# First stage of a two-block network kernel: another order of activations, loads and modulation tiles, and products of constants on TensorE

### Which function is being tuned?

```python
def rmsnorm(x, g):
    xf = x.astype(jnp.float32)
    y = xf * lax.rsqrt(jnp.mean(xf * xf, axis=-1, keepdims=True) + EPS)
    return (y * g.astype(jnp.float32)).astype(x.dtype)
def modulate(h, shift, scale):
    return h * (1.0 + scale[:, None, :]) + shift[:, None, :]
...
        mod_lat = jnp.split(jax.nn.silu(c) @ w_ada[l] + b_ada[l], 6, axis=-1)
        mod_ctx = jnp.split(jax.nn.silu(c_ctx)[None, :] @ w_ada[l] + b_ada[l], 6, axis=-1)
        sh1, sc1, gt1, sh2, sc2, gt2 = mod_lat
...
        pl = project(modulate(rmsnorm(x, g_mix[l]), sh1, sc1), w_in[l], w_dec_up[l], b_dec[l])
        pc = project(modulate(rmsnorm(ctx, g_mix[l]), sh1c, sc1c), w_in[l], w_dec_up[l], b_dec[l])
```

### What does the change do?

ScalarE's activation of the conditions waits for two of the constants instead of all, and a second weight unit is rounded before the Ln of the norm. TensorE multiplies a tile of ones by itself 10 times as soon as it is there, 2 times after each of the first three sums of squares and 8 times after the fourth, into a bank that nothing reads at that time; the first mod_sums moves behind the squares. The wait for the vector of constants (vec) moves from the head of VectorE's program to the first use. SyncE's order of loads becomes unit 0, unit 1, ada 0, 1, 2, unit 2, ada 3, unit 3, in place of unit and ada by turns. The places of mod_sums and mod_turn between the products, and of turn_in and modulation on VectorE, are set anew, and so are the roundings of weight units 1 to 3 and of w_decay on ScalarE.

```diff
--- before.py
+++ after.py
@@ -290,9 +290,16 @@
                     sp.wait_ge(S["row_sums"], k - 3)
                 sp.dma_start(ada1_w[k % 4][:, :, :], dram["w_ada_first"][k]).then_inc(S[f"ada_full{k % 4}"], 16)
 
-            for s in range(4):
+            def unit(s):
                 sp_unit(sp, s, 0, dram["w_qkv"][0, s])
-                ada(s)
+
+            unit(0)
+            unit(1)
+            for k in range(3):
+                ada(k)
+            unit(2)
+            ada(3)
+            unit(3)
             sp.dma_start(dd_raw[:, :], dram["w_decay"]).then_inc(S["dd_in"], 16)
             for k in range(4, KC):
                 ada(k)
@@ -589,7 +596,13 @@
             mm.then_inc(S["row_turned"], 1)
 
         def pe_start(pe):
-            pe.wait_ge(S["const_ready"], 1)
+            def keep_clock(n):
+
+                for i in range(n):
+                    pe.matmul(ps[:, 6, 0:P], ones[:, :], ones[:, :], start=True, stop=True)
+
+            pe.wait_ge(S["const_step"], 3)
+            keep_clock(10)
 
             def mod_sums(k):
 
@@ -656,22 +669,34 @@
             for i in range(4):
                 pe.wait_ge(S["norm_pair"], i + 1)
                 pe.matmul(ps[:, 4, :], ones[:, :], sq0[2 * i][:, :], start=(i == 0), stop=(i == 3)).then_inc(S["sq0_mm"], 1)
-                if i == 2:
-                    mod_sums(0)
+                keep_clock(2 if i < 3 else 8)
+            pe.wait_ge(S["const_ready"], 1)
             for k in (0, 1):
+                mod_sums(k)
                 mod_turn(k)
-                mod_sums(k + 1)
-            for k in range(KC - 2):
-                work = stage(k)
-                if k:
-                    mod_sums(k + 2)
-                if k == 0:
-                    mod_turn(2)
-                    pairs(work)
-                else:
-                    pairs(work[:1])
-                    mod_turn(k + 2)
-                    pairs(work[1:])
+            mod_sums(2)
+            pairs(stage(0))
+            mod_turn(2)
+            pairs(stage(1))
+            mod_sums(3)
+            pairs(stage(2)[:2])
+            mod_turn(3)
+            pairs(stage(2)[2:])
+            mod_sums(4)
+            pairs(stage(3)[:1])
+            mod_turn(4)
+            pairs(stage(3)[1:])
+            mod_sums(5)
+            pairs(stage(4)[:1])
+            mod_turn(5)
+            pairs(stage(4)[1:4])
+            mod_sums(6)
+            pairs(stage(4)[4:6])
+            mod_turn(6)
+            pairs(stage(4)[6:])
+            mod_sums(7)
+            pairs(stage(5))
+            mod_turn(7)
             pairs(stage(6))
             pairs(stage(7)[:1])
             pe.wait_ge(S["row_copied"], KC - 1)
@@ -1231,14 +1256,16 @@
 
         def act_start(act):
             act.wait_ge(S["small_in"], 16)
-            act.wait_ge(S["const_ready"], 1)
+            act.wait_ge(S["const_step"], 2)
             act.activation(cond_pad[:, :, 0:2], cond_col[:, :, :], ACT.Silu).then_inc(S["cond_ready"], 1)
             for k in range(KC):
                 if k % 2 == 0:
                     act.wait_ge(S[f"x_in{k // 2}"], 16)
                 act.activation(sq0[k][:, :], x_all[:, k, 0:T], ACT.Square, scale=ROOT).then_inc(S["norm_sq"], 1)
             act_hi(act, 0, 0)
+            act.wait_ge(S["const_ready"], 1)
             act.activation(spare[:, 8:9], ones[:, 0:1], ACT.Ln)
+            act_hi(act, 1, 0)
             act.wait_ge(S["sq0_mm"], 4)
             act_rstd(act, 0, rstd0[:, 0:T], ps[:, 4, :])
 
@@ -1252,9 +1279,9 @@
             for k in range(KC):
                 act.wait_ge(S["h_val"], k + 1)
                 act.activation(h1_hi[:, k, :], nv0[k % 2][:, :], ACT.Identity, bias=mod1[:, k, 0:1]).then_inc(S["h_hi"], 1)
-                if k < 3:
-                    act_hi(act, k + 1, 0)
-                if k == 3:
+                if k in (2, 3):
+                    act_hi(act, k, 0)
+                if k == 4:
                     act.wait_ge(S["dd_in"], 16)
                     act.activation(dd_hi[:, :], dd_raw[:, :], ACT.Copy).then_inc(S["dd_hi"], 1)
             act.wait_ge(S["x_in0"], 32)
@@ -1698,8 +1725,6 @@
 
         def dve_start(dve):
 
-            dve.wait_ge(S["vec_in"], 16)
-
             for i in range(4):
                 dve.wait_ge(S["norm_sq"], 2 * i + 2)
                 dve.tensor_tensor(sq0[2 * i][:, :], sq0[2 * i][:, :], sq0[2 * i + 1][:, :], ALU.add).then_inc(S["norm_pair"], 1)
@@ -1733,16 +1758,22 @@
                                          in1=h1_hi[:, k, :].bitcast(F32), op0=ALU.add, op1=ALU.subtract)\
                    .then_inc(S["h_lo"], 1)
 
+            dve.wait_ge(S["vec_in"], 16)
+            turn_in(0)
+            modulation(0)
+            dve.wait_ge(S["norm_rstd"], 2)
             for k in range(2):
+                value(k)
+                turn_in(k + 1)
+                modulation(k + 1)
+                low(k)
+            value(2)
+            low(2)
+            for k in range(3, KC):
                 turn_in(k)
                 modulation(k)
-            dve.wait_ge(S["norm_rstd"], 2)
-            for k in range(KC):
                 value(k)
                 low(k)
-                if k + 2 < KC:
-                    turn_in(k + 2)
-                    modulation(k + 2)
 
             def ctx_value(k):
 
```

### What did one profiled run look like?

The page is one execution under the profiler, slowest core; times in us unless marked ns, Lnnn a source line. Parts: engine busy times, 40 slices in busy tenths (PEclk is TensorE's granted clock), DMA queues, the critical chain, the costliest instruction groups (busy, mean ns, idle before and its releaser), DMA issues.

```text
span 2185.6 us, 29957 instructions
## 1 busy us (share of the span) xinstructions
PE 2153.8 (99%) x10965; PEld 1742.8 (80%) x10965; DVE 959.3 (44%) x1420; ACT 876.1 (40%) x1317; POOL 904.2 (41%) x458
## 2 busy tenths in 40 slices
PE   7999999999999999999999999999999999999997
PEld 4887676688888888888878888888888878888886
DVE  3315555553356222122975333212688884333211
ACT  3414454463334222234374233323567654333222
POOL 3322322334444444453765444444333234444442
PEclk9999999999999999999999999999999999999999
DMA  7221211246543332233213232233222123322232
GB/s 304 68 67 60 68 58 68 78 149 207 182 164 109 99 97 93 79 93 108 77 58 111 96 99 96 75 94 122 78 78 64 52 77 99 98 99 96 76 97 70
DMA packets 63811, 216.45 MB, mean 99 GB/s; under 512 B 7104, under 2 KB 8256, under 8 KB 62592
## 3 DMA queue, kind: packets, MB, share of 16 engines
q1 hardware_dynamic: 63744, 215.55, 30.3%
HBM read 213.42 MB, written 2.10 MB: 99 GB/s over the span
## 4 chain that ended last, share of the span: by engine, by line
PE 92%; DVE 3%; ACT 2%; issue 1%; DMA 1%; SPq 0%; DVEq 0%; ACTq 0%
PE ps L534 28%; PE ps L536 28%; PE ps L535 28%; PE ps L812 1%; PE ps L824 1%; PE ps L1075 1%; DMA x_res<-in_x 1%; DVE acc L2008 1%; PE ps L832 0%; PE ps L989 0%; PE ps L987 0%; PE ps L988 0%; DMA vec<-in_vectors 0%; PE ps L763 0%; PE ps L658 0%
## 5 line engine op out<-in xcount | busy, mean ns | idle before, releaser
L387 POOL TENSOR_TENSOR w_lo<-w_raw,w_hi 128x1024 fp32r<-128x1024 f32 (+2 forms) x376 | 845.0, 2256 | 1171.4 <-ACT w_hi L1209 1171.3
L534 PE MATMUL ps<-h_hi,w_lo 128*128 128x512 f32 x1888 | 746.0, 395 | 2.4 <-DVE h_lo L1732 2.1
L536 PE MATMUL ps<-h_hi,w_hi 128*128 128x512 f32 x1888 | 735.9, 390 | 0.0
L535 PE MATMUL ps<-h_lo,w_hi 128*128 128x512 f32 x1888 | 735.5, 390 | 0.0
L1209 ACT ACTIVATE w_hi<-w_raw 128x1024 fp32r<-128x1024 f32 (+2 forms) x376 | 370.6, 995 | 541.9 <-PE ps L536 527.2
L534 PEld LDWEIGHTS ps<-h_hi,w_lo 128*128 128x128 f32 x1888 | 354.7, 188 | 91.4 <-issue 16.1
L536 PEld LDWEIGHTS ps<-h_hi,w_hi 128*128 128x128 f32 x1888 | 354.7, 188 | 74.9
L535 PEld LDWEIGHTS ps<-h_lo,w_hi 128*128 128x128 f32 x1888 | 355.0, 188 | 71.8 <-issue 1.0
L534 PE MATMUL ps<-gu_hi,w_lo 128*128 128x512 f32 x528 | 205.4, 389 | 0.0
L535 PE MATMUL ps<-gu_lo,w_hi 128*128 128x512 f32 x528 | 205.4, 389 | 0.0
L536 PE MATMUL ps<-gu_hi,w_hi 128*128 128x512 f32 x528 | 205.4, 389 | 0.0
(11 more groups left out here) (393 smaller groups left out, 2440.6 us busy)
## 6 DMA issues: line engine op xcount, KB each, us to landing
w_raw<-in_w_ffn_in SPq DMA_DIRECT2D x132, 512.0 KB, 3.4
w_raw<-in_w_hg SPq DMA_DIRECT2D x40, 512.0 KB, 3.6
w_raw<-in_w_ffn_out SPq DMA_DIRECT2D x48, 384.0 KB, 3.1
w_raw<-in_w_conv_gate SPq DMA_DIRECT2D x32, 512.0 KB, 3.5
w_raw<-in_w_merge SPq DMA_DIRECT2D x32, 512.0 KB, 4.3
ada_w<-in_w_ada SPq DMA_DIRECT2D x32, 512.0 KB, 4.6
w_raw<-in_w_ffn_out SPq DMA_DIRECT2D x48, 320.0 KB, 2.9
w_raw<-in_w_cp SPq DMA_DIRECT2D x20, 512.0 KB, 3.5
```

The costliest lines, as they stand in the source:

```text
L387: pool.tensor_tensor(w_lo[s][:, 0:n], raw[s][:, 0:n], w_hi[s][:, 0:n].bitcast(F32), ALU.subtract).then_inc(lo_done[s], 1)
L534: pe.matmul(out, wl, hi, start=first, stop=False)
L535: pe.matmul(out, wh, lo, start=False, stop=False)
L536: return pe.matmul(out, wh, hi, start=False, stop=last)
```

### How long did it take before?

| what | before |
|---|---|
| time, median of 3 runs | 2187.39 us (2186.28 to 2187.68) |
| the profiled execution: its time | 2187.32 us |
| its span in the profile | 2185.6 us |
| TensorE (PE) busy | 2153.8 us, 99% of the span |
| VectorE (DVE), ScalarE (ACT), GpSimd (POOL) busy | 959.3, 876.1, 904.2 us |
| mean granted TensorE clock | 0.997 of full speed |
| the chain that ended last | PE 92%, DVE 3%, ACT 2%, issue 1%, DMA 1% |

### What was predicted before the run?

Latency, not TensorE's work, was taken to bind the kernel where the change acts. 5.4 us from earlier dense products less 0.5 us for gaps gave 2187.4 - 4.9 = 2182.5 us; predicted 2182.3 us, range 2179.3 to 2186.5.

### What happened to the run time?

Change in run time: -0.15%.

The changed kernel took 2184.15 us (median of 20 runs, 2181.99 to 2187.68), the kernel before 2187.74 us (median of 20 runs, 2185.3 to 2189.7). The medians lie 3.6 us apart, and the ratio estimated from all runs is 0.9985 with a 95% interval of 0.9979 to 0.9991. The profiled execution of the changed kernel took 2185.49 us, with a span of 2183.8 us, so it is one of the longer ones.

The account below looks back on a forecast made before the run.

Parts of the forecast that it names:

- latency binds the first stage: Before the dense products, latency rather than TensorE's work binds; the first product with more work waiting behind it starts at 29.19 us.
- the lead is kept: After the dense products start: all that brings this start forward stays to the end, TensorE being busy for nearly all the rest.
- the operation held up by GpSimd: VectorE's amp of 1.41 us shrinks, because GpSimd has its second split done earlier.
- the sums of squares and the rstd: Head of the chain: first three sums (5.46 us) take about half; squares summed at 12.3 us, not 18.6; rstd 17.5, not 21.2.
- ScalarE's table load: Start of ScalarE's program: the load, at 7.45 us before, starts about 2.5 us earlier; squares then follow the arrival of x.
- the modulation tiles' loads: Modulation tile 0's load, one weight tile later, lands at about 14 us, so the tile is ready before the rstd.
- The two steps of value, turn, modulation and low part: Chain behind the rstd for two tiles, about 3.1 us each: first low part at 20.6 us, second at 23.7 us.
- the slow stretch of the clock: TensorE's stretch at granted 0.66, 30 to 35 us before, comes again after the sparse stretch, neither gained nor lost.
- one block of work counted on the wrong side: Start of TensorE's dense products: about 23.8 instead of 29.19 us, counted as 5.4 us gained.
- the forecast shift of the start: Dense products on TensorE start at about 23.8 instead of 29.19 us: 5.4 us gained.
- The 0.5 us taken off for gaps at the third and fourth weight tile: Gaps at the third and fourth weight tile: 0.5 us taken off the 5.4 us gained.

### Why was the prediction right in its result, and which of its steps were off?

The forecast was 2182.3 us, within 2179.3 to 2186.5 us, with a chance of 0.64 for more than 0.2% faster and of 0.31 for a change within 0.2%. The kernel took 2184.15 us, 3.6 us less by the medians, with a ratio of 0.9985 (0.9979 to 0.9991). The direction and the range held. The gain was 3.6 us instead of about 5, and it fell into the class that was given the smaller chance. The working itself ended at 2182.5 us; no term stands for the 0.2 us between that and the forecast. That the time came out within 2 us of the forecast is in part luck, since several steps were off by a microsecond or more and partly cancel.

**The main cause of the measured outcome.** The sums of the squares of x start at 7.43 instead of 11.01 us, because VectorE no longer waits for the vector of constants (its transfer ended at 10.14 us) and ScalarE no longer for GpSimd's last constant (table load at 2.19 instead of 7.45 us). They end before 13.4 instead of at 18.6 us, and the chain behind them (the reciprocal root rstd, then value, high and low part of the first tiles), which held TensorE back until 29.19 us, is short enough to let it go at 25.75 us. With both waits put back and the rest of the change kept, the kernel took 2189.74 us, 5.6 us more; with the wait for the vector alone 2189.19 us; with ScalarE's wait alone 2189.63 us. So the gain needs the removal of both.

The 5.6 us are more than the whole gain, and not the price of the waits alone. With both waits back, 3.9 us of the chain are the products of constants between and behind the sums of squares, which in the changed kernel lie mostly beside other waits. That fits with these three kernels being 1.3 to 1.9 us slower than the kernel before. The waits were not put back in a kernel without the constants.

The gain came with the new order too. With the early head, but the old order of loads, modulation tiles and roundings, the kernel took 2186.62 us, 1.2 us less than before by the medians and not clear of noise (ratio 0.9989 to 1.0007). In its trace the sums for modulation tile 0 waited 2.05 us for their load, ahead of the last sum of squares, and the load of tile 3, which landed at 26.31 us, stood in the chain that ended last. Which part of the new order gives how much was not measured.

**Right: latency binds the first stage, and the lead is kept.** The prediction said that latency, not TensorE's work, binds the first stage, and that TensorE is busy for nearly all of the rest. The first stage ended 3.7 us earlier (58.3 for 62.0 us), and the median fell by 3.6 us. The profiled pair alone would not show it: its lead is 3.7 us up to 658.8 us, and then about 2 us of it go, most of them in a stretch at half clock from 662.3 to 665.7 us that the execution of the kernel before did not have.

**Right: the operation held up by GpSimd.** The amp is the small VectorE operation that makes the factor of a tile from its scale and g. The prediction said that the one of modulation tile 2 (1.41 us) would shrink, because GpSimd's second split (its subtraction for the low part of a weight unit) is done earlier. It took 0.23 us. In the kernel before it stood in the chain that ended last, so this is up to 1.2 us of the earlier start.

**Right in direction: the sums of squares and the rstd.** The sums were expected done at 12.3 us and ended at about 13.3 us; one took 1.1 instead of 1.8 us. ScalarE's table load was expected 2.5 us earlier and came 5.3 us earlier, but the squares then waited for x until 5.50 us. The prediction put the shorter sums down to the constant products ahead of them. That fits, since without the constants the four sums took 6.14 us with little or no wait between them, 1.5 us each. But it saves little time here: with the constants, from the start of the first sum to the end of the fourth, it was 5.9 us, since they wait for the squares. The Ln starts at 15.46 us in any case, when ScalarE has rounded its second weight unit, and the rstd is there at 18.07 instead of 17.5 us. Whether the constants give anything in the end is not resolved: without them the kernel took 2185.57 us, 1.4 us more by the median, with the same estimated ratio to the kernel before, 0.9985 (0.9976 to 0.9994).

**Off: the modulation tiles' loads.** Modulation tile 0 was to be ready before the rstd, its load landing at about 14 us. Its sums started at 15.86 us, after TensorE had been idle for 0.70 us, with nothing but this load left to wait for in the program. Its amp ended at 18.62 us, and the value of tile 0 started at 18.73 instead of 17.5 us. The sums for tile 2 waited for their load until 20.79 us, and it is this load, not the rstd, through which the chain of the changed kernel runs:

```profile
6.69 14.05 DMA ada_w<-in_w_ada_first
```

The loads issued ahead of them (x, vec, two weight units, the tiles before) share a queue that ran at 411 to 427 GB/s from 10 to 35 us. In another execution, of the kernel without the constants, the same order of loads let the sums for tile 2 start at 19.95 us, so up to 0.8 us of this lateness can be that of one execution. The two steps of value, turn, modulation and low part were put at about 3.1 us each. The first took 2.9 us (18.73 to 21.63 us), the second 4.1 us (to 25.70 us), because it stood behind the modulation of tile 2.

**Off: the slow stretch of the clock.** It was to come again after the sparse stretch, neither gained nor lost. It moved from the dense products at 30.2 to 33.6 us to the sparse work at 20.6 to 24.0 us. There it made the sums for tile 2 take 1.94 instead of 1.07 us, and the three products behind them 1.43 instead of 0.87 us. By these numbers I estimate 1.4 of the 1.95 us by which the dense products started late (25.75 instead of 23.8 us), and leave 0.5 us to the loads. The dense products, which had lost about 1.3 us to the stretch (products 0.43 us apart instead of 0.23 for some 6 products), ran at full clock. So the two sides nearly cancel, and "neither gained nor lost" came out right by luck.

**Off: one block of work counted on the wrong side.** The two start times of the dense products, 29.19 and 23.8 us, were compared as if the same work were left. In the kernel before the sums for tile 3 are already done at 29.19 us; in the changed one they follow at 28.0 us and take 1.0 us.

The corrected sum is 5.4 (the forecast shift of the start) - 1.95 (late start) - 1.0 (sums for tile 3) + 1.3 (dense products at full clock) = 3.75 us, against 3.7 us measured at the end of the first stage. Its terms are read to some tenths, so that it meets the measured value so closely is chance. The 0.5 us taken off for gaps at the third and fourth weight tile were not needed: TensorE has no gap after 25.75 us.

**The load order's part.** With the loads in the old order the kernel took 2186.43 us. In its trace the sums for tile 2 started 0.7 us later and the dense products 0.8 us later. The rounding of the second weight unit, whose load then comes behind one modulation tile, waited 1.19 us, so that the Ln started at 16.18 instead of 15.46 us. The rest of the 2.3 us goes with a longer stretch at half clock in that execution, to 32.1 us, and is not split further.

What stays open is how much of the 3.6 us comes from the mean clock. Of the 20 runs of the changed kernel 6 had a granted clock of 0.998, with a median of 2183.3 us, and 7 had 0.996, with 2185.6 us; of 33 runs of the kernel before none had 0.998 and 26 had 0.996, with 2187.9 us. At an equal 0.996 the gain is 2.3 us. So perhaps 1.3 us is that the changed kernel is slowed less often; what decides where such a stretch falls was not tested.

The clock's two levels bear on this. In the changed kernel with the wait for the vector put back, the first sum of squares took 2.07 us after more than 4 us without a product, and the last one 1.02 us. The Trainium skill, page "TensorE: Matmul & The Clock Gate", section "What's actually happening", says that the array runs at 1.2 GHz when idle or cold and at 2.4 GHz once it has been busy. By that rule these are its two levels, and the trace agrees: they are a factor of two apart.

### What carries over to other kernels?

When two waits on different engines end close together at the head of a chain (10.14 us for the load and 10.0 us for ScalarE's squares here), remove both, and price each of them only with the other gone. Count what else stands in the chain once a wait is back: here it was 3.9 us of products of constants, which cost nothing while they lay beside other waits. Do not count on such products to warm TensorE: they were lost when it then stood for about 4 us, and in one kernel even after 0.63 us. Before two start times are compared, list the work that is already done at each. When the chain ahead gets shorter, follow each load's landing, for the next limit was there in this kernel (20.74 us). And compare the end of two profiles as well as the start: a single slow stretch of the clock far behind the change took 1.5 of 3.7 us of lead in one execution.

### What did the runs show of the hardware?

The granted clock's low stretches in the first 35 us differ in place and length with small changes of the work: 30.2 to 33.6 us in the kernel before, 20.6 to 24.0 us in the changed one, 19.4 to 29.6 us without the constants, 21.9 to 32.1 us with the old loads, 23.2 to 30.0 us with the head alone, and 30.5 to 33.9 us with both waits put back. They fall on dense products too: in the old-load kernel products of 0.63 us ran one after the other from 26.5 to 30.7 us. With both waits put back, or one of them, there was one more, which began while TensorE stood ahead of the first sum of squares (with both from 10.1 to 16.9 us). Such a stretch also comes far behind the change: 662.3 to 665.7 us in the changed kernel's execution, 664.5 to 667.9 us in that without the constants, and none there in that of the kernel before. Each was seen in one execution, so how much of this is the kernel and how much chance is open.

Ten products of constants at the start did not always lift the clock. In the changed kernel the first sum of squares, 0.37 us after them, took 1.12 us. With the old loads, 0.63 us after them, it took 2.07 us, and the second 1.63 us.

Loads issued in the same order landed at different times from one execution to another: the sums for modulation tile 2, which wait for their load, started at 20.79 us in the changed kernel and at 19.95 us without the constants.

A small VectorE operation was held until GpSimd's long one ended. The amp takes 0.23 us alone; in the kernel before it took 1.41 us from 25.54 us on, to 26.95 us, beside this split on GpSimd (timeline), which ends at 26.92 us:

```profile
24.54 2.38 POOL L387 TENSOR_TENSOR w_lo<-w_raw,w_hi 128x1024 fp32r<-128x1024 f32 x1 [8.05 <-ACT w_hi L1209]
```

The Trainium skill, page "SBUF — State Buffer", section "SBUF: two separate sides", says that VectorE and GpSimd share a pair of ports, which one of them holds for a whole instruction while the other is blocked. On VectorE's side it names the instructions in a two-port mode, and those with two inputs in on-chip memory if GpSimd's instruction reads there too. The trace agrees as far as it goes: the amp reads mod and vec, both in on-chip memory, and ended 0.03 us after the split. Beside the next split, from 29.38 to 31.75 us, the addition that takes one input from ps, the accumulation memory, was not held, and the amp behind it was:

```profile
30.69 0.16 DVE L1716 TENSOR_TENSOR mod<-ps,vec 128x4 f32<-128x4 f32 x1 [1.22 <-PE ps L616]
30.89 0.89 DVE L1720 TENSOR_SCALAR amp<-mod,vec 128x2 f32<-128x2 f32 x1
```
